# LayerNorm statistics products inside weight pairs, pairwise squares, and up pairs finished with rows from ScalarE, in an eight-core hybrid encoder layer

## The chip, the cores and the metric

One Trainium2 chip. One program runs on all 8 cores, each on its own 128 of the 1024 frames, with no exchange between them. The metric is the device time in microseconds of the slowest core. TensorE (PE) does the matmuls, VectorE (DVE), ScalarE (ACT) and GpSimd (POOL) the rest, SyncE (SP) issues the weight loads.

## The reference, cut to what matters

```python
def _layer_norm(x, g, b):
    mu = jnp.mean(x, axis=-1, keepdims=True)
    var = jnp.mean(jnp.square(x - mu), axis=-1, keepdims=True)
    return (x - mu) * lax.rsqrt(var + LN_EPS) * g + b

def _conv_ffn(x, w_up, conv_w, conv_b, w_down):
    a, g = jnp.split(x @ w_up, 2, axis=-1)
    a = causal_depthwise_conv3(a, conv_w) + conv_b
    return (jax.nn.gelu(a) * g) @ w_down

h = hybrid_mixer(x)                       # three branches, gates, one output projection (wo)
x1 = layer_norm(alpha * x + h)            # LayerNorm 0
x2 = layer_norm(alpha * x1 + cross_attention(x1, mem))   # LayerNorm 1
out = layer_norm(alpha * x2 + conv_ffn(x2))              # LayerNorm 2
```

D_MODEL is 1024, D_FF 2816, everything is float32. The change touches LayerNorm 0, LayerNorm 1 and the first four of the 22 column pairs of the product with w_up.

## The kernel before, in words

**Tiling.** A core holds its tokens transposed: 8 tiles (k) of 128 channels by OWN = 130 tokens (128 of its own and 2 halo tokens ahead of them, which the convolution needs). Weights come in slots of 1 MB, each 8 tiles of 128 rows by 256 columns. One slot makes one *pair*: two groups (f = 0, 1) of 8 matmuls (k = 0 to 7), each group into its half of one PSUM bank. A float32 matmul has two records in the trace, so a pair of `pe_pair` or `pe_unscaled_pair` has 32 records. In the memory pairs (km, vm, vl; key and value products of the 256 memory tokens) operands are split into high and low parts, and a pair has 48 records.

**Order.** Each engine's program is written out by hand, and semaphores tie them. The stretch around the change goes, on PE: four pairs `km`, four pairs `wo` (mixer output), `vm` 0 to 2, four pairs `xq`, the cross attention, four pairs `xo`, 22 pairs `up`, four pairs `down`. SP loads the slots (L1237) into 14 homes in SBUF, in order of use, each as soon as the pair that used the home before is done. `up` and `down` pairs rotate over PSUM banks 4 to 7, so pair `up` 4 waits (`wait_banks`) until DVE has emptied the bank of pair `up` 0.

**LayerNorm 0 (which = 0).** DVE evicts each `wo` pair into RT (L1919) and adds it into LNT (L937, L939), which counts `added`. PE runs pair `vm` 0, then `pe_mean` (L925: a product of LNT with ones, whose result, the mean in every row, goes to bank 0). DVE subtracts it from RT in two halves (L952), ACT loads the Sqrt table (L990) and squares each half into SQ (L993), DVE sums the 8 tiles of SQ with one `reduce_sum` (L945) behind the second half. PE runs pair `vm` 1, then `pe_variance` (L930, into bank 1), then `vm` 2. DVE adds epsilon (L960), ACT takes the root (L1009), DVE the reciprocal with one Newton step (L962 to L966), DVE and POOL multiply one half of RT each (L980), DVE scales tiles 0 to 3 (L971), ACT tiles 4 to 7 (L1015) into XF, which the `xq` pairs read.

**LayerNorm 1 (which = 1) and the unscaled up pairs.** The same steps, with the first four `up` pairs on PE meanwhile. These (UNSCALED = 4, `pe_unscaled_pair`, L535) don't wait for the LayerNorm: they multiply CG, the uncentred sum with the gain applied (ACT writes its tiles 0 to 6, L1003, DVE tile 7, L1926), and two more columns that give the product with the bias and with minus the gain. `pe_mean` stands between pairs 0 and 1, `pe_variance` between 1 and 2, and behind pair 3 PE transposes XF (`pe_turn_residual`, L1115). DVE then masks the halo columns of XF (L1024) and finishes each unscaled pair by itself: a copy of the two columns (L2001), both halves times rstd (L2002, L2003), plus mean times the column (L2004, L2005), plus the other column and times the halo mask ONEM (L2006), then the three convolution taps (L2010, L2012), ACT's Gelu (L1518), and the product with the gate half (L2019), which empties the bank. The other 18 pairs (L518) multiply XF.

```python
            for i, m in enumerate(STAGE_PAIRS["up"]):
                if i == 1:
                    pe_mean(pe, 1, OWN)
                elif i == 2:
                    pe_variance(pe, 1, OWN)
                if i == UNSCALED:
                    pe_turn_residual(pe)
```

Of the kernel before, what the change touches and what calls it, by code (L numbers as in the profile page):

```python
# [21 lines left out]
ALU = mybir.AluOpType  # L22
# [229 lines left out]
def hybrid_layer(nc, xT, x_own, memT, w_slots, w_ff, b_ff, b_cols, su_bias, valid_u, valid_k, fox_halo_mask,  # L252
                 ca_mask, ca_halo_mask, halo_on, g_row, b_row, back_count, lam_re, lam_im, log_dt, b_re, b_im, c_re, c_im,
                 ssm_d, rel, rel_halo, conv, ln_cols, cum_scratch, out):
    with ExitStack() as ctx:
# [81 lines left out]
        CG, ONEM = at("CG", 35.5, KD * (OWN + 2)), at("ONEM", 61.25, OWN)  # L337
# [35 lines left out]
        def raw_piece(q):  # L373
# [49 lines left out]
        gained = sem("ln1_gained")  # L423
# [98 lines left out]
        def pe_unscaled_pair(pe, m):  # L522
# [4 lines left out]
            for f in range(2):  # L527
                for k in range(KD):
# [6 lines left out]
                    mm = pe.matmul(dst[:, f, :], w[:, c0:c0 + P], cg[:, k, :], start=(k == 0), stop=(k == KD - 1))  # L535
            mm.then_inc(pair_done, 1)
# [419 lines left out]
        def dve_ln_end(dve, which, x, y, w, chain):  # L956
# [11 lines left out]
            ln_normalise(dve, which, x, w, 0).then_inc(ln["normed0"], 1)  # L968
            dve.wait_ge(ln["normed0"], 1)
            for k in range(4):  # L970
                sc = dve.tensor_scalar(y[:, k, :], x[:, k, :], ln_col(which, 0, k), ln_col(which, 1, k), ALU.mult,  # L971
                                       ALU.add)
            sc.then_inc(ln["scaled0"], 1)
# [9 lines left out]
        def pool_ln_end(pool, which, x, w):  # L983

            pool.wait_ge(lns[which]["rstd"], 1)
            ln_normalise(pool, which, x, w, 1).then_inc(lns[which]["normed"], 1)
# [24 lines left out]
        def act_ln_scale(act, which, x, y, w):  # L1011
            ln = lns[which]
            act.wait_ge(ln["normed"], 1)
            for k in range(4, KD):
# [238 lines left out]
        def _(pool):  # L1253
# [96 lines left out]
            pool_ln_end(pool, 0, rt, OWN)  # L1350
# [781 lines left out]
```

## Time and profile before

| what | value |
|---|---|
| time, median of 3 runs (lowest to highest) | 611.44 us (611.07 to 667.85) |
| time of the profiled execution | 610.51 us |
| its span on the slowest core (core 7) | 608.7 us |
| spans of cores 0 to 7 | 606.6, 607.0, 606.7, 606.7, 605.0, 607.2, 607.8, 608.7 us |
| mean granted TensorE clock of cores 0 to 7 | 0.994, 0.992, 0.994, 0.991, 0.995, 0.992, 0.994, 0.989 |
| busy on core 7 | PE 97%, weight loads 91%, DVE 56%, ACT 33%, POOL 15% |

The time is the profiled execution's own, 1.8 us more than the span of its slowest core, which runs from the first to the last instruction. PE is busy nearly all the time, so the time can fall in two ways: PE gets less work, or the stretches in which it waits or runs at a lower granted clock get shorter. 667.85 is one disturbed run of the three.

### The profile page before, as it was taken

The page shows a single profiled execution, that of the slowest core. Times are in us where ns is not written, and L with a number is a line of the kernel's source. Part 1 is how long each engine was busy: PE and PEld are TensorE (multiplying, and loading weights), DVE is VectorE, ACT ScalarE, POOL GpSimd, SP SyncE. Part 2 cuts the span into 40 slices and gives each one's busy share as a digit, 9 for nine tenths or more (in the row PEclk, how much of TensorE's full clock was granted, in tenths as well). Part 3 has the DMA queues.
Part 4 walks back from the last instruction along what each step waited for, and adds up shares of the span by engine and source line. Part 5 has one row for each costly group of instructions (what it writes and reads, how often), then busy time and mean ns, then how long its engine had stood idle before and what let it go on. Part 6 is the DMA issues. An engine that isn't in the chain of part 4 may idle for free.

```text
span 608.7 us, 11818 instructions; the slowest of 8 cores (605.0 to 608.7 us)
## 1 busy us (share of the span) xinstructions
PE 588.6 (97%) x4907; PEld 554.2 (91%) x4907; DVE 338.0 (56%) x916; ACT 203.7 (33%) x410; POOL 92.9 (15%) x160
## 2 busy tenths in 40 slices
PE   6999999999999999999999999999999989999994
PEld 6989887899999999987888989999899979999994
DVE  2879992465767664123641636442612277546894
ACT  4638214212122211233552634330523232113670
POOL 3300000000044466302312620000101010000000
PEclk7999999999999999999999999999999998999999
DMA  7812212010210324599996865999584996999201
GB/s 221 243 51 93 72 26 114 0 70 3 67 40 34 105 74 144 166 303 310 305 341 220 285 209 165 312 342 338 174 289 144 301 331 238 285 293 307 82 1 36
DMA packets 19610, 108.56 MB, mean 178 GB/s; under 512 B 3346, under 2 KB 4914, under 8 KB 8420
## 3 DMA queue, kind: packets, MB, share of 16 engines
q1 hardware_dynamic: 15408, 97.01, 48.1%
q0 software_dynamic: 3568, 10.73, 6.6%
q8 instruction: 39, 0.64, 0.4%
q14 instruction: 15, 0.12, 0.1%
q10 hardware_dynamic: 580, 0.06, 0.1%
HBM read 107.23 MB, written 0.56 MB: 177 GB/s over the span
## 4 chain that ended last, share of the span: by engine, by line
PE 87%; issue 5%; DVE 3%; ACT 2%; DMA 1%; POOLq 0%; POOL 0%; DVEq 0%; SPq 0%
PE PS L518 29%; PE PS L596 17%; PE PS L604 13%; PE PS L1621 7%; PE PS L1140 5%; PE PS L555 4%; PE PS L791 2%; PE PS L805 2%; PE PS L638 1%; PE PS L853 1%; PE PS L579 1%; DMA RAW<-in_w_slots 1%; PE PS L675 1%; PE PS L688 1%; PE PS L857 1%
## 5 line engine op out<-in xcount | busy, mean ns | idle before, releaser
L518 PE MATMUL PS<-XF,RAW 128*128 128x130 f32 (+1 forms) x704 | 80.8, 278 | 2.6 <-DVE HP L2019 2.6
L518 PEld LDWEIGHTS PS<-XF,RAW 128*128 128x128 f32 x704 | 80.5, 194 | 3.0 <-DVE HP L2019 2.8
L596 PE MATMUL PS<-WH,XH 128*128 128x256 f32 x280 | 80.3, 287 | 0.0
L596 PE MATMUL PS<-WL,XH 128*128 128x256 f32 x280 | 78.6, 281 | 0.0
L596 PE MATMUL PS<-WH,XL 128*128 128x256 f32 x280 | 78.5, 281 | 0.0
L518 PE MATMUL PS<-XRES,RAW 128*128 128x130 f32 x512 | 60.0, 276 | 0.0
L518 PEld LDWEIGHTS PS<-XRES,RAW 128*128 128x128 f32 x512 | 58.3, 190 | 1.2 <-issue 1.0
L596 PEld LDWEIGHTS PS<-WH,XH 128*128 128x128 f32 x280 | 52.8, 188 | 2.3 <-ACT VC L617 0.4
L596 PEld LDWEIGHTS PS<-WL,XH 128*128 128x128 f32 x280 | 52.7, 188 | 0.0
L596 PEld LDWEIGHTS PS<-WH,XL 128*128 128x128 f32 x280 | 52.7, 188 | 0.0
L604 PE MATMUL PS<-XH,WH 128*128 128x512 f32 (+1 forms) x128 | 46.6, 364 | 0.0
L604 PE MATMUL PS<-XH,WL 128*128 128x512 f32 (+1 forms) x128 | 46.0, 360 | 0.0
L604 PE MATMUL PS<-XL,WH 128*128 128x512 f32 (+1 forms) x128 | 46.0, 359 | 0.0
L899 DVE CUSTOM_DVE_ANT_0 SB<-PS,MB 128x1024 f32<-128x1024 f32 (+1 forms) x16 | 16.4, 1025 | 32.5 <-PE PS L791 17.2
L497 DVE TENSOR_TENSOR WKL<-RAW,WKH 128x1024 fp32r<-128x1024 f32 x16 | 18.9, 1221 | 17.5 <-ACT WKH L490 17.4
L604 PEld LDWEIGHTS PS<-XH,WH 128*128 128x128 f32 x128 | 24.1, 188 | 3.3
L604 PEld LDWEIGHTS PS<-XH,WL 128*128 128x128 f32 x128 | 24.1, 188 | 2.8
L604 PEld LDWEIGHTS PS<-XL,WH 128*128 128x128 f32 x128 | 24.1, 188 | 2.7
L739 POOL TENSOR_TENSOR YG<-T 128x130 f32<-128x130 f32 x16 | 7.7, 479 | 122.7 <-DVE T L704 122.6
L1178 DVE TENSOR_TENSOR WDL<-RAW,WDH 128x1024 fp32r<-128x1024 f32 (+1 forms) x24 | 25.8, 1128 | 0.0
L1140 PE MATMUL PS<-WDH,HPH 128*128 128x256 f32 x88 | 25.0, 284 | 0.0
L1518 ACT ACTIVATE GL<-CV 128x128 f32<-128x128 f32 x22 | 6.8, 310 | 54.1 <-DVE CV L2012 54.1
(386 smaller groups left out, 1270.5 us busy)
## 6 DMA issues: line engine op xcount, KB each, us to landing
RAW<-in_w_slots SPq DMA_DIRECT2D x87, 1024.0 KB, 7.8
XRAW<-in_xT SPq DMA_DIRECT2D x8, 513.0 KB, 8.6
MB<-cum_scratch POOLq DMA_DIRECT2D x8, 512.0 KB, 16.2
MB<-in_rel POOLq DMA_DIRECT2D x8, 320.0 KB, 8.4
RAW<-in_w_slots SPq DMA_DIRECT2D x8, 128.0 KB, 9.9
MRAW<-in_memT POOLq DMA_DIRECT2D x1, 1024.0 KB, 19.0
XRES<-in_x_own POOLq DMA_DIRECT2D x1, 520.0 KB, 6.7
GROW<-in_g_row POOLq DMA_DIRECT2D x1, 512.0 KB, 10.2
```

Of the source, the lines that this page charges most:

```text
L497: dve.tensor_tensor(WKL[HOME[n]][:, c], RAWS[HOME[n]][:, c], WKH[i % 2][:, c].bitcast(F32), ALU.subtract).then_inc(mem_lo, 1)
L518: mm = pe.matmul(dst[:, f, t], w[:, c0:c0 + P], x[:, k, t], start=(k == 0), stop=(k == nk - 1))
L555: pe.matmul(bank(block_bank(b))[:, 0:256], x_[:, k, P * b:P * b + P], w0_slice(w_, k), start=(k == 0 and x_ is xh and w_ is wh), stop=False)
L596: mm = pe.matmul(dst[:, 0:256], x_[:, k, p0:p0 + P], w_(q)[:, w], start=(k == 0 and x_ is xh and w_ is wh), stop=(k == KD - 1 and x_ is xl ...
L604: mm = pe.matmul(dst[:, 0:n], w_(q)[:, w], x_[:, k, p0:p0 + n], start=(k == 0 and i == 0), stop=(k == KD - 1 and i == 2))
L739: pool.tensor_tensor(YG[:, g:g + OWN], t4(0), t4(1), ALU.add).then_inc(yadd, 1)
L791: mm = pe.matmul(PS[:, c0:c0 + w], q[r, p, HALO:OWN], keys[r, p, k0 + c:k0 + c + w], start=True, stop=(kind != "fox" or not last))
L805: mm = pe.transpose(turn_bank(u, g)[:, i * P:(i + 1) * P], src[:, col:col + P], IDN[:, :])
L899: dve.tensor_tensor_reduce(prob_tile(u)[:, 0:n], PS[:, c0:c0 + n], bias, 1.0, LOWEST, ALU.add, ALU.max, MX[:, b:b + 1]).then_inc(s_sum, 1)
L1140: mm = pe.matmul(dst, hp_tile(x, k), w, start=(k == 0 and i == 0), stop=(k == FF_TILES - 1 and i == 2))
L1178: dve.tensor_tensor(WDL[HOME[q // 2]][:, c0:c0 + w], raw_piece(q)[:, 0:w], WDH[d % WD_RING][:, 0:w].bitcast(F32), ALU.subtract).then_inc(w ...
L1621: mm = pe.matmul(dst[:, f, :], a, b, start=(k == 0 and t == 0), stop=(k == KD - 1 and t == 2))
```

## The change

It does five things. `pe_mean` and `pe_variance` are issued inside a pair, not behind it: for LayerNorm 0 between the two groups of `vm` 0 and of `vm` 1; for LayerNorm 1 behind (f = 0, k = 7) of `up` 0 and behind (f = 1, k = 2) of `up` 1. In LayerNorm 0 ACT's table load, squares and root are put ahead of its evictions, and DVE's sum of squares ahead of its weight split. The squares are summed by `tensor_tensor` adds in place: one for each half behind its square, then two more. The Newton step has one instruction less and two are `scalar_tensor_tensor`. In LayerNorm 1 DVE normalises both halves, and POOL does nothing; ACT scales tiles 0 to 3 and DVE tiles 4 to 7. For the unscaled pairs ACT copies the two columns and builds, for each group, a row UR = mean times one column plus the other, into a double buffer, one pair ahead; DVE multiplies both groups by rstd at once into UX, adds UR, and masks only two halo columns. ACT loads the Gelu table right behind the root.

```diff
-        def pe_unscaled_pair(pe, m):
+        def pe_unscaled_pair(pe, m, within=None):
...
                     mm = pe.matmul(dst[:, f, :], w[:, c0:c0 + P], cg[:, k, :], start=(k == 0), stop=(k == KD - 1))
+                    if within and (f, k) == within[1]:
+                        within[0](pe, 1, OWN)
             mm.then_inc(pair_done, 1)
...
-        def dve_ln_add_squares(dve, which, x2):
+        def dve_ln_add_squares(dve, which, x2, chain):
 
-            dve.wait_ge(lns[which]["squared"], 2)
-            dve.reduce_sum(LNT[:, 3 * OWN:4 * OWN], x2.rearrange("p k t -> p t k"),
-                           AXX).then_inc(lns[which]["added"], 1)
+            for h in range(2):
+                dve.wait_ge(lns[which]["squared"], h + 1)
+                chain(dve.tensor_tensor(x2[:, 4 * h:4 * h + 2, :], x2[:, 4 * h:4 * h + 2, :],
+                                        x2[:, 4 * h + 2:4 * h + 4, :], ALU.add))
+            chain(dve.tensor_tensor(x2[:, 0:2, :], x2[:, 0:2, :], x2[:, 4:6, :], ALU.add))
+            dve.tensor_tensor(LNT[:, 3 * OWN:4 * OWN], x2[:, 0, :], x2[:, 1, :],
+                              ALU.add).then_inc(lns[which]["added"], 1)
...
             chain(dve.reciprocal(t(2), t(1)))
-            chain(dve.tensor_tensor(t(3), t(2), t(2), ALU.mult))
+            chain(dve.scalar_tensor_tensor(t(3), t(2), -0.5, t(2), ALU.mult, ALU.mult))
             chain(dve.tensor_tensor(t(3), t(3), t(0), ALU.mult))
-            chain(dve.tensor_scalar(t(3), t(3), -0.5, 1.5, ALU.mult, ALU.add))
-            dve.tensor_tensor(t(2), t(2), t(3), ALU.mult).then_inc(ln["rstd"], 1)
+            dve.scalar_tensor_tensor(t(2), t(3), 1.5, t(2), ALU.add, ALU.mult).then_inc(ln["rstd"], 1)
             dve.wait_ge(ln["rstd"], 1)
...
+        def dve_ln_end_early_rows(dve, x, y, w, chain):
+
+            dve_ln_rstd(dve, 1, w, chain)
+            dve.tensor_tensor(LNT[:, 3 * OWN:4 * OWN], LNT[:, 2 * OWN:3 * OWN], bank(0)[:, 0:OWN],
+                              ALU.mult).then_inc(lns[1]["rstd"], 1)
+            for h in range(2):
+                ln_normalise(dve, 1, x, w, h).then_inc(lns[1]["normed"], 1)
+            dve.wait_ge(lns[1]["normed"], 2)
+            dve_ln_scale(dve, 1, x, y, w, 1)
...
+        def act_up_rows(act, i):
+
+            m = STAGE_PAIRS["up"][i]
+            wait_pair(act, m)
+            act.activation(up_shift(i), pair_out(m, OWN + 2)[:, :, OWN:OWN + 2], ACT.Copy).then_inc(up_rows, 1)
+            act.wait_ge(up_rows, 3 * i + 1)
+            if i == 0:
+                act.wait_ge(lns[1]["rstd"], 2)
+            for f in range(2):
+                act.activation(ur[:, i % 2, f, :], LNT[:, 3 * OWN:4 * OWN], ACT.Identity,
+                               bias=up_shift(i)[:, f, 0:1], scale=up_shift(i)[:, f, 1:2]).then_inc(up_rows, 1)
...
@@ scalar
             for j, m in enumerate(STAGE_PAIRS["vm"]):
+                if j == 0:
+                    act_ln_begin(act, 0, rt, sq, OWN)
+                elif j == 1:
+                    act_ln_sqrt(act, 0, OWN)
                 after_pair(m)
...
             act_ln_sqrt(act, 1, OWN)
+            act.activation(WARM[:, :], DC[:, 5:6], ACT.Gelu_apprx_tanh)
+            act_up_rows(act, 0)
             act_ln_scale(act, 1, rt, xf, OWN)
+            act_up_rows(act, 1)
...
                                ACT.Gelu_apprx_tanh).then_inc(gelu_done, 1)
+                if i + 2 < UNSCALED:
+                    act_up_rows(act, i + 2)
...
@@ tensor
-            def memory_pair(m):
+            def memory_pair(m, between=None):
...
                 for f in range(2):
+                    if f and between:
+                        between(pe, 0, OWN)
...
-                memory_pair(m)
-                if j == 0:
-                    pe_mean(pe, 0, OWN)
-                elif j == 1:
-                    pe_variance(pe, 0, OWN)
+                memory_pair(m, (pe_mean, pe_variance, None)[j])
...
-                if i == 1:
-                    pe_mean(pe, 1, OWN)
-                elif i == 2:
-                    pe_variance(pe, 1, OWN)
...
-                    pe_unscaled_pair(pe, m)
+                    pe_unscaled_pair(pe, m, {0: (pe_mean, (0, KD - 1)), 1: (pe_variance, (1, 2))}.get(i))
...
@@ vector
-            chain(dve.memset(ONEM[:, :], 1.0))
-            chain(TS(ONEM[:, 0:HALO], ONEM[:, 0:HALO], DC[:, 6:7], None, ALU.mult))
...
-                    if i == 0:
-                        chain(TT(mean, rstd, bank(0)[:, 0:OWN], ALU.mult))
-                    shift = MX[:, 4 * (i % 2):4 * (i % 2) + 4].rearrange("p (f c) -> p f c", f=2)
-                    chain(dve.tensor_copy(shift, ps[:, :, OWN:OWN + 2]))
-                    TT(gate, ps[:, 1, HALO:OWN], rstd[:, HALO:OWN], ALU.mult)
-                    chain(TT(row, ps[:, 0, 0:OWN], rstd, ALU.mult))
-                    STT(gate, mean[:, HALO:OWN], shift[:, 1, 1:2], gate, ALU.mult, ALU.add)
-                    chain(STT(row, mean, shift[:, 0, 1:2], row, ALU.mult, ALU.add))
-                    chain(STT(row, row, shift[:, 0, 0:1], ONEM[:, :], ALU.add, ALU.mult))
+                    ps = pair_out(m, OWN + 2)[:, :, 0:OWN]
+                    both = ux[:, i % 2]
+                    row, gate = both[:, 0, :], both[:, 1, HALO:OWN]
+                    rstd = LNT[:, 2 * OWN:3 * OWN].unsqueeze(1).to_broadcast([P, 2, OWN])
+                    if i >= 2:
+                        dve.wait_ge(*emptied(m - 2))
+                    chain(TT(both, ps, rstd, ALU.mult))
+                    dve.wait_ge(up_rows, 3 * i + 3)
+                    chain(TT(both, both, ur[:, i % 2], ALU.add))
+                    chain(TS(row[:, 0:HALO], row[:, 0:HALO], DC[:, 6:7], None, ALU.mult))
...
-                    STT(hp[:, i, :], gate, shift[:, 1, 0:1], gl, ALU.add, ALU.mult).then_inc(pr_dve, 1)
+                    TT(hp[:, i, :], gl, gate, ALU.mult).then_inc(pr_dve, 1)
```

## Rows read from the trace of the kernel before

**Rows 1.** Who waited for whom, PE on core 7: total us, times, longest.

```profile
PE PS L518 <- DVE HP L2019: 2.6, 1, 2.6
PE PS L930 <- DVE LNT L945: 1.8, 2, 1.3
```

**Rows 2.** Windows, core 7: stretch; PE, PEld, DVE, ACT, POOL busy; granted clock, DMA, GB/s.

```profile
500.00:503.00 3.00, 0.43 (x3) 0.33 (x3) 2.38 (x10) 0.31 (x1) 0.00 (x0) 1.00 1.02 314
503.00:508.00 5.00, 5.00 (x33) 5.00 (x32) 4.23 (x16) 0.51 (x2) 0.00 (x0) 0.66 0.73 246
```

**Rows 3.** The same stretch on core 0.

```profile
503.00:508.00 5.00, 5.00 (x47) 5.00 (x47) 4.17 (x14) 0.51 (x2) 0.00 (x0) 1.00 1.02 326
```

**Rows 4.** Timeline of PE around the variance product of LayerNorm 0.

```profile
430.61 0.28 PE L1621 MATMUL PS<-WKL,MH 128*128 128x256 f32 x1
432.14 0.49 PE L930 MATMUL PS<-LNT,ONES 128*128 128x130 f32 x2 [1.25 <-DVE LNT L945]
...
432.59 0.28 PE L1621 MATMUL PS<-WKH,ML 128*128 128x256 f32 x1
```

**Rows 5.** Timeline of DVE in LayerNorm 0.

```profile
420.19 0.29 DVE L939 TENSOR_TENSOR LNT<-LNT 128x130 f32<-128x130 f32 x1
...
426.53 2.36 DVE L497 TENSOR_TENSOR WKL<-RAW,WKH 128x1024 fp32r<-128x1024 f32 x2
```

**Rows 6.** Timeline of PE over the unscaled up pairs.

```profile
483.41 3.76 PE L535 MATMUL PS<-CG,RAW 128*128 128x132 f32 x32
487.01 0.39 PE L925 MATMUL PS<-LNT,ONES 128*128 128x130 f32 x2
487.23 3.76 PE L535 MATMUL PS<-CG,RAW 128*128 128x132 f32 x32
...
491.87 7.37 PE L535 MATMUL PS<-CG,RAW 128*128 128x132 f32 x64
499.07 1.04 PE L1115 MATMUL PS<-IDN,XF 128*128 128x128 f32 x8
502.68 27.51 PE L518 MATMUL PS<-XF,RAW 128*128 128x130 f32 x229 [2.57 <-DVE HP L2019]
```

**Rows 7.** Timeline of ACT in LayerNorm 1.

```profile
484.56 1.28 ACT L990 ACT_TABLE_LOAD   x1
485.86 0.20 ACT L990 ACTIVATE WARM<-DC 128x1 f32<-128x1 f32 x1
488.16 1.24 ACT L993 ACTIVATE SQ<-RT 128x520 f32<-128x520 f32 x2 [2.10 <-DVE RT L952]
...
496.79 1.65 ACT L1015 ACTIVATE XF<-RT,LNC 128x130 f32<-128x130 f32 x4 [4.08 <-POOL RT L980]
```

**Rows 8.** Timeline of DVE in LayerNorm 1 and the first unscaled pair.

```profile
484.34 0.42 DVE L937 TENSOR_TENSOR LNT<-LNT,RT 128x260 f32<-128x260 f32 x1
484.80 0.30 DVE L939 TENSOR_TENSOR LNT<-LNT 128x130 f32<-128x130 f32 x1
487.43 1.30 DVE L952 TENSOR_TENSOR RT<-RT,PS 128x520 f32<-128x520 f32 x2 [2.34 <-PE PS L925]
...
492.07 0.30 DVE L960 TENSOR_SCALAR LNT<-PS 128x130 f32<-128x130 f32 x1 [0.58 <-PE PS L930]
...
495.00 0.70 DVE L980 TENSOR_TENSOR RT<-RT,LNT 128x520 f32<-128x520 f32 x1
495.74 1.88 DVE L971 TENSOR_SCALAR XF<-RT,LNC 128x130 f32<-128x130 f32 x4
...
498.48 0.23 DVE L1024 TENSOR_SCALAR XF<-XF,DC 128x8 f32<-128x8 f32 x1 [0.59 <-ACT XF L1015]
...
500.70 0.35 DVE L2010 TENSOR_SCALAR CV<-LNT,CONV 128x128 f32<-128x128 f32 x1
...
502.27 0.35 DVE L2019 SCALAR_TENSOR_TENSOR HP<-LNT,MX,GL 128x128 f32<-128x128 f32 x1 [0.38 <-ACT GL L1518]
```

**Rows 9.** Who waited for whom, SyncE's DMA queue, from 460 to 570 us.

```profile
SPq L1237 <- PE PS L518: 74.1, 20, 8.6
```

More of the change, by code:

```diff
@@ L336, in hybrid_layer @@
         WDL = {b: at(f"WDL{b}", RAW_KB[b], 2048, F32R) for b in sorted({HOME[q // 2] for q in DOWN_PIECES})}
-        CG, ONEM = at("CG", 35.5, KD * (OWN + 2)), at("ONEM", 61.25, OWN)
+        CG, UR = at("CG", 35.5, KD * (OWN + 2)), at("UR", 129.25, 2 * 2 * OWN)
+        UX = at("UX", 131.3125, 2 * 2 * OWN)
         CV, GL = at("CV", 62, 2 * QN), at("GL", 63, 2 * QN)
@@ L954, in dve_ln_begin, with dve_ln_rstd @@
                                   ALU.subtract).then_inc(ln["centred"], 1)
-        def dve_ln_end(dve, which, x, y, w, chain):
+        def dve_ln_rstd(dve, which, w, chain):
             ln = lns[which]
@@ L962, in dve_ln_end, with dve_ln_scale @@
             chain(dve.reciprocal(t(2), t(1)))
-            chain(dve.tensor_tensor(t(3), t(2), t(2), ALU.mult))
+            chain(dve.scalar_tensor_tensor(t(3), t(2), -0.5, t(2), ALU.mult, ALU.mult))
             chain(dve.tensor_tensor(t(3), t(3), t(0), ALU.mult))
-            chain(dve.tensor_scalar(t(3), t(3), -0.5, 1.5, ALU.mult, ALU.add))
-            dve.tensor_tensor(t(2), t(2), t(3), ALU.mult).then_inc(ln["rstd"], 1)
+            dve.scalar_tensor_tensor(t(2), t(3), 1.5, t(2), ALU.add, ALU.mult).then_inc(ln["rstd"], 1)
             dve.wait_ge(ln["rstd"], 1)
-            ln_normalise(dve, which, x, w, 0).then_inc(ln["normed0"], 1)
-            dve.wait_ge(ln["normed0"], 1)
-            for k in range(4):
+        def dve_ln_scale(dve, which, x, y, w, h):
+            for k in range(4 * h, 4 * h + 4):
                 sc = dve.tensor_scalar(y[:, k, :], x[:, k, :], ln_col(which, 0, k), ln_col(which, 1, k), ALU.mult,
                                        ALU.add)
-            sc.then_inc(ln["scaled0"], 1)
+            sc.then_inc(lns[which]["scaled0"], 1)
+        def dve_ln_end(dve, x, y, w, chain):
+            dve_ln_rstd(dve, 0, w, chain)
+            ln_normalise(dve, 0, x, w, 0).then_inc(lns[0]["normed"], 1)
+            dve.wait_ge(lns[0]["normed"], 1)
+            dve_ln_scale(dve, 0, x, y, w, 0)
+        def dve_ln_end_early_rows(dve, x, y, w, chain):
[6 more added lines that the diff above has]
+            dve_ln_scale(dve, 1, x, y, w, 1)
         def ln_col(which, c, k):
@@ L981, in ln_normalise, with pool_ln_end @@
                                      LNT[:, 2 * OWN:2 * OWN + w].unsqueeze(1).to_broadcast([P, 4, w]), ALU.mult)
-        def pool_ln_end(pool, which, x, w):
-            pool.wait_ge(lns[which]["rstd"], 1)
-            ln_normalise(pool, which, x, w, 1).then_inc(lns[which]["normed"], 1)
+        def pool_ln_end(pool, x, w):
+            pool.wait_ge(lns[0]["rstd"], 1)
+            ln_normalise(pool, 0, x, w, 1).then_inc(lns[0]["normed_high"], 1)
         def act_ln_begin(act, which, x, x2, w):
@@ L1012, in act_ln_scale @@
             ln = lns[which]
-            act.wait_ge(ln["normed"], 1)
-            for k in range(4, KD):
+            act.wait_ge(ln["normed" if which else "normed_high"], 1)
+            for k in (range(4) if which else range(4, KD)):
                 act.activation(y[:, k, :], x[:, k, :], ACT.Identity, bias=ln_col(which, 1, k),
@@ L1984, in _ @@
             dve_ln_begin(dve, 1, rt, OWN)
-            dve_ln_add_squares(dve, 1, sq)
-            dve_ln_end(dve, 1, rt, xf, OWN, chain)
+            dve_ln_add_squares(dve, 1, sq, chain)
+            dve_ln_end_early_rows(dve, rt, xf, OWN, chain)
             dve_ln_mask(dve)
```

22 lines of the change are left out of this document (10 added, 12 removed).

## The prediction

> **What bounds the kernel now.** I read four views, in this order. The waits of PE come first, since PE is busy 97% of the span: two kinds of its waits are what the change works on. They are 2.6 us before the first scaled up pair, released by the gate product that empties the bank of up pair 0, and 1.8 us in two waits before the variance products, the longer 1.3 us [rows 1].  Second, the windows around 503 us. On core 7 the granted clock is 1.00 up to 503 us, also while PE stands, and has a mean of 0.66 in the five us behind; core 0 keeps 1.00 over the same stretch. The level it fell to is the lower one, 1.2 GHz instead of 2.4. Core 7 issued 33 matmul records there and core 0 47 [rows 2, 3]. 14 records at the pitch of 0.1125 us (32 records between 483.41 and 487.01 [rows 6]) are 1.6 us; a stretch whose mean is 0.66 for 5 us has lost 1.7 us of full clock. So the wait costs core 7 not 2.6 but 4.3 us. Third and fourth, the timelines of PE and of ACT and DVE through the two LayerNorms, to see which instruction releases each wait and how early it could.
>
> The weights do not bind. SyncE waits 74.1 us for PE ahead of 20 loads between 460 and 570 us [rows 9]: a home comes free and the load goes out; PE never waits for one. If PE runs ahead by five us, so do the homes.
>
> **LayerNorm 0.** Pair vm 1's last record starts at 430.61 and the variance product at 432.14; the stream would have gone on 0.11 later, so it came 1.42 late, and its own records last 0.49 behind a wait where the mean product's last 0.39 [rows 4, 6]: 1.5 us in all. The change puts the mean product half a pair, 24 records or 2.7 us at the pitch above, ahead. The sum is ready at 420.48 [rows 5] and PE gets there at about 422. DVE centres, ACT squares (its table is now loaded ahead, while it waits for the pair), DVE adds: with the lengths worked out below for LayerNorm 1 (0.42 until DVE reads the bank, 1.30, 0.65, 1.2) the last add ends at about 425.6. The variance product stands in the middle of vm 1, at about 427.9, so it is 2 us early. It costs PE the same 0.22 us there as between pairs. On DVE the weight split of vm 2 (to 428.9 [rows 5]) now stands behind the adds and ahead of the epsilon; from 428.9 the root and Newton chain (2.8), one half normalised (0.7) and four scalings (1.9) end at 434.3, POOL and ACT with the other half at about 435, and xq reads them from 437 on. **Gain 1.5 us**; bounds 1.2 (the plain idle time) and 1.6.
>
> **LayerNorm 1, up to rstd.** The mean product comes behind 16 records of up 0: 483.41 + 16 x 0.1125 = 485.21. The sum it needs is ready at 484.80 + 0.30 = 485.10 [rows 6, 8]. That is close, 0.1 us, and the wait is now inside the pair: everything of PE is queued behind it. If the sum were late by what a semaphore takes, PE would lose 0.1. It stood at 487.01, so it moves by 1.8. DVE read the bank 0.42 behind its start: 485.63 now. Centring takes 1.30 with its halves 0.65 apart; the squares follow at 486.4 and 486.95, each 0.62 or so (1.24 for two), and end at 487.6. The first add of the first half (0.42, a 128x260 pass) is over by then; the others are 0.42 + 0.42 + 0.30 with 0.03 between [rows 7, 8]: 488.9. So the product of up 1, at 487.23 + 22 x 0.1125 = 489.71, finds it ready with 0.8 us to spare. PE's loss between up 1 and up 2 goes: up 2 started at 491.87, and without a wait it would at 487.23 + 34 x 0.1125 = 491.05. **Gain 0.8 us**; bounds 0.5 and 0.9.
>
> The table load of ACT hides ahead of this. It starts at 484.56, the next ACTIVATE at 485.86, 1.30 later [rows 7], and ACT is ready at 486.06, before the first half is centred at 486.3.
> By the Trainium skill (ScalarE: Activation LUTs, What ACT_TABLE_LOAD costs) each switch takes about 2.66 us, since about 1.38 us of drain follow the load. By that figure the squares would end at about 488.7 and the adds at 489.9, 0.2 us too late for the new place of the product, and the sum below would be 0.2 smaller. This trace shows 1.30 us up to the next instruction; the trace decides.
>
> DVE starts the epsilon 0.42 behind the product, at 490.13 instead of 492.07. From there to the normalisation it took 495.00 - 492.07 = 2.93; one pass of under 0.3 goes and two passes turn from 0.29 to 0.35: 2.8 us, rstd at 492.9 [rows 8].
>
> **LayerNorm 1, behind rstd.** DVE: mean times rstd 0.3 (493.2); both halves of RT, 0.70 each, where before POOL did one and ACT waited for POOL until 496.79 [rows 7] (1.35, to 494.55); four scalings 1.88 (496.45); two masks, 0.38 (496.85) [rows 8]. ACT meanwhile: the Gelu table from 490.8 to 492.1, under DVE's Newton step; the rows of pair 0 at 493.2, two passes of the form of the scalings (four in 1.65 [rows 7]), 0.9 us; four scalings behind them, to 495.75; the rows of pair 1 to 496.8. ACT ends ahead of DVE, so DVE alone sets the end.
>
> **The evictions.** For a pair: two 128x260 passes at 0.42 + 0.03, a halo mask of 0.23 + 0.03, then from the first tap to the gate product as before, 502.27 - 500.70 = 1.57, and the gate product at 0.29 instead of 0.35: 3.05 us. The price of the first pass, which reads PSUM with a broadcast rstd, is in no row; bounds are the SBUF pass of that size (0.42) and a half of 128x520 with PSUM (0.65) [rows 8]; I take 0.43. Pair 0's bank is empty at 496.85 + 3.05 = 499.9, PE goes on 0.06 later, at 499.95, instead of 502.68. PE itself ends the four pairs 0.8 earlier: transposes from 498.25, and their eight records end at 499.15 [rows 6]. A **wait of 0.8 us stays**; up 4 comes **2.7 us** earlier (which holds the 0.8 of the variance wait). Bounds: nothing is late and the wait is gone, 3.5; ACT's rows, queued ahead of its scalings, on DVE's path by a whole pair of passes and the first pass at 0.65, 1.5. The next evictions repeat every 3 us against 3.6 of a PE pair, so up 5 to up 7 wait for nothing; ACT's new passes, some 1.1 us for a pair, stand in a queue that waited over 3 us for each pair.
>
> **The clock.** A wait of 2.57 us preceded the fall on core 7; the wait of 1.25 us before the variance product preceded none [rows 2, 4, 6]. With 0.8 left I expect none: **1.7 us** more on core 7. Core 0, which had no fall there, gains only 4.2 and would stand at 606.6 - 4.2 = 602.4; core 7 at 608.7 - 5.9 = 602.8. They meet, so the slowest core still gains all of it. Lower bound of this term 0, upper 1.7.
>
> **Sum**, against the profiled execution's own 610.51 (span 608.7 and 1.8 around it): 1.5 + 2.7 + 1.7 = 5.9, which makes 604.6. The median of the runs, 611.44, is 0.9 above that execution, so 605.5 for a median. Nothing else of PE's work changes: it has the same number of products. Removing ONEM's two instructions and POOL's half in LayerNorm 1 is worth nothing by itself, since neither was ahead of anything that waited.
>
> **Rivals.**
> 1. *The clock falls anyway* on the core that ends last, because the remaining wait is enough or because the falls at the start decide which core is last. For it: not all cores with the same 2.6 us wait fell, so the fall isn't set by the wait alone. Against: nothing under 2.57 us brought one here. 611.44 - 4.2 = 607.2. Chance 0.2.
> 2. *The wait before up 4 stays long*, 2 us or more: ACT's row passes delay its scalings, DVE waits for the rows or the broadcast pass costs 0.65. For it: two engines now alternate on this chain. Against: ACT is 0.7 us ahead at the masks. Gain 1.5 + 1.5 and no or half a clock term: 608.0. Chance 0.13.
> 3. *The change does not do what it says in one place*: the product inside up 0 waits for its sum, the later steps shift, and the gain is LayerNorm 0's alone: 611.44 - 1.5 = 609.9. Chance 0.04.
> 4. *DVE becomes the bound over the unscaled pairs*, the case on the other side. Place: up 4 to up 7, each of which needs a bank emptied by an eviction. It costs something from an eviction of over 3.6 us; from 5.2 us it eats the gain (three more pairs by 1.6, and up 4 by 2), and at 6 us, twice my figure, up 4 is 0.2 us later than before and the three others 2.4 each: 611.44 - 1.5 + 0.2 + 7.2 = 617.3. For it: each eviction now has a wait for ACT inside. Against: the old eviction, with more passes, took 3.6. Chance 0.02.
> 5. *All waits go*, the one before up 4 too: 604.7 and below. I count it with the forecast, 0.61 together.
>
> **How the numbers follow.** Likeliest 605.5. The range goes from 604.0 (rival 5 with a quieter median) to 608.6 (rivals 1 and 2 inside) and leaves some 1.5 in 10 out. A measurement of this kernel can tell about 2% from no change, 12 us; all cases but a doubled version of rival 4 lie within: faster by over 2% 0.02, within 2% 0.96, slower by over 2% 0.02.
>
> **What would show it.** Right: PE has no wait before either variance product; DVE's epsilon of LayerNorm 1 starts some 2 us after the middle of up 1's span, 6.7 us behind the first unscaled record (it was 8.7); the wait before the first scaled pair is 0.5 to 1.1 us; no core shows a lower granted clock behind it. Wrong: an eviction pitch over 3.6 us, a wait inside up 0, ACT as releaser of a pass of DVE in the evictions, or a clock of under 1.00 around 500 us.

## The result, and the profile after

The changed kernel takes 604.93 us (median of 6 runs, 603.79 the fastest), the kernel before 611.32 in the runs beside it. The ratio is 0.990, with a 95% interval of 0.9886 to 0.9913: 6.1 us less, 5.3 to 7.0. Two of the six runs of each kernel were in a slower state (624 us and more); the medians hold them, the ratio doesn't. The profiled execution has spans of 600.8, 600.8, 603.1, 600.0, 600.4, 599.4, 600.8 and 600.7 us on cores 0 to 7. The forecast was 605.5 us.

Since the slowest core is another one now (core 2, before core 7), single times of two cores cannot be subtracted. The table takes, on each core, the time between the first TensorE records of fixed places in the timeline, and of these the median over the cores (for the kernel before, the last stretch is given apart for cores whose granted clock fell behind up 4 and for the others).

| stretch, us | before | after | less |
|---|---|---|---|
| start to first pair vm 0 | 417.6 | 417.8 | |
| vm 0 to the first xq pair (LayerNorm 0) | 19.46 | 17.79 | 1.67 |
| xq to up 0 | 45.03 | 44.96 | 0.07 |
| up 0 to up 4 (LayerNorm 1 and its pairs) | 19.26 | 15.76 | 3.50 |
| up 4 to the end, cores whose clock fell | 106.0 | | 1.7 |
| up 4 to the end, the others | 105.0 | 104.3 | 0.65 |

In the three middle stretches all eight cores agree within 0.04 us, in both kernels. The sum is 6.9 us for a core whose clock fell before, and 5.9 for one whose clock did not. The first stretch is where a run's slowest core is made: it ranges from 416.5 to 420.3 us after, so a single execution's slowest span says little to the microsecond.

The waits of PE on core 2, after (us in total, times, longest; the first lines belong to the kernel's start):

```profile
PE PS L642 <- ACT TJ L1458: 0.8, 1, 0.8
PE PS L1672 <- issue: 0.6, 1, 0.6
PE PS L809 <- DVE SB L921: 0.5, 2, 0.3
PE PS L1080 <- ACT QX L1501: 0.5, 1, 0.5
```

Neither line of [rows 1] has a counterpart: no wait before a variance product, none before up 4. The chain that ended last shows LayerNorm 0 on core 2 as PE alone:

```profile
420.49 2.87 PE PS L1672 x24
423.36 0.23 PE PS L929 x2
423.59 5.75 PE PS L1672 x48
429.34 0.23 PE PS L934 x2
429.57 8.63 PE PS L1672 x72
```

The two products stand between the halves of their pairs and cost 0.23 us each; where [rows 4] had 1.25 us of idle time there is none. A half of such a pair, 24 records, takes 2.87 us. The windows on core 7 behind up 4, beside [rows 2] (same columns):

```profile
500.00:505.00 5.00, 5.00 (x47) 5.00 (x46) 3.83 (x13) 0.89 (x4) 0.00 (x0) 1.00 1.01 400
```

47 records in 5 us at clock 1.00, where there had been 33 at 0.66. On no core does the granted clock fall between 20 us and the last pair.

PE's timeline over the unscaled pairs, core 2, after, to set beside [rows 6]:

```profile
483.00 1.96 PE L537 MATMUL PS<-CG,RAW 128*128 128x132 f32 x16
484.80 0.43 PE L929 MATMUL PS<-LNT,ONES 128*128 128x130 f32 x2
485.07 4.44 PE L537 MATMUL PS<-CG,RAW 128*128 128x132 f32 x38
489.35 0.39 PE L934 MATMUL PS<-LNT,ONES 128*128 128x130 f32 x2
489.57 8.49 PE L537 MATMUL PS<-CG,RAW 128*128 128x132 f32 x74
497.89 1.04 PE L1158 MATMUL PS<-IDN,XF 128*128 128x128 f32 x8
498.77 21.41 PE L520 MATMUL PS<-XF,RAW 128*128 128x130 f32 x190
```

The mean product's 0.43 us is 0.04 above a free one: it did wait for its sum, by that little. And the transposes run straight into up 4. The same stretch on DVE, beside [rows 8]:

```profile
489.77 0.29 DVE L968 TENSOR_SCALAR LNT<-PS 128x130 f32<-128x130 f32 x1 [1.20 <-PE PS L934]
...
492.43 0.29 DVE L993 TENSOR_TENSOR LNT<-LNT,PS 128x130 f32<-128x130 f32 x1
492.64 1.30 DVE L1005 TENSOR_TENSOR RT<-RT,LNT 128x520 f32<-128x520 f32 x2
493.98 1.12 DVE L979 TENSOR_SCALAR XF<-RT,LNC 128x130 f32<-128x130 f32 x4
495.29 0.37 DVE L1049 TENSOR_SCALAR XF<-XF,DC 128x8 f32<-128x8 f32 x2 [0.19 <-ACT XF L1040]
495.56 0.42 DVE L2042 TENSOR_TENSOR UX<-PS,LNT 128x260 f32<-128x260 f32 x1
...
498.32 0.29 DVE L2058 TENSOR_TENSOR HP<-GL,UX 128x128 f32<-128x128 f32 x1 [0.38 <-ACT GL L1565]
498.53 0.42 DVE L2042 TENSOR_TENSOR UX<-PS,LNT 128x260 f32<-128x260 f32 x1
```

The line that matters is L979. It is four scalings as in [rows 8], the same form and count, and takes 1.12 us instead of 1.88. The bank of up 0 is empty at 498.61, 0.16 before PE gets to up 4. An eviction repeats after 2.97 us (495.56 to 498.53). ACT's timeline, beside [rows 7]:

```profile
490.10 0.31 ACT L1034 ACTIVATE LNT<-LNT 128x130 f32<-128x130 f32 x1 [2.85 <-DVE LNT L968]
490.43 1.28 ACT L1557 ACT_TABLE_LOAD   x1
491.72 0.20 ACT L1557 ACTIVATE WARM<-DC 128x1 f32<-128x1 f32 x1
...
492.82 0.89 ACT L1068 ACTIVATE UR<-LNT,MX 128x130 f32<-128x130 f32 x2 [0.83 <-DVE LNT L993]
493.61 1.65 ACT L1040 ACTIVATE XF<-RT,LNC 128x130 f32<-128x130 f32 x4
```

With the Gelu table in place, ACT stands 0.8 us until DVE has the product that the rows need, and no table is loaded between the Gelu, Copy and Identity passes that follow.

### The profile page after: what moved, and what is told of

Its sections match the earlier page's. It is cut to its first block, busy times and chain, and to the rows that moved or that the text cites. A ratio compares the mean times of both kernels' runs of the same rounds, so it can differ in the third digit from the quotient of the medians.

```text
span 603.1 us, 11829 instructions; the slowest of 8 cores (599.4 to 603.1 us)
## 1 busy us (share of the span) xinstructions
PE 586.9 (97%) x4907; PEld 552.3 (92%) x4907; DVE 333.7 (55%) x907; ACT 208.0 (34%) x423; POOL 91.3 (15%) x159
## 4 chain that ended last, share of the span: by engine, by line
PE 91%; DVE 3%; DMA 2%; ACT 2%; SPq 1%; issue 1%; DVEq 0%
PE PS L520 31%; PE PS L600 17%; PE PS L608 13%; PE PS L1672 8%; PE PS L1183 5%; PE PS L537 2%; PE PS L795 2%; PE PS L809 2%; DMA RAW<-in_w_slots 2%; PE PS L642 1%; PE PS L857 1%; PE PS L583 1%; PE PS L679 1%; SPq L1283 1%; PE PS L692 1%; PE PS L861 1%
## 5 line engine op out<-in xcount | busy, mean ns | idle before, releaser
L520 PE MATMUL PS<-XF,RAW 128*128 128x130 f32 (+1 forms) x704 | 79.0, 275 | 0.0
L520 PEld LDWEIGHTS PS<-XF,RAW 128*128 128x128 f32 x704 | 78.9, 191 | 0.0
L1183 PE MATMUL PS<-WDL,HPH 128*128 128x256 f32 x88 | 24.9, 283 | 0.0
```

The costliest lines, as they stand in the source:

```text
L520: mm = pe.matmul(dst[:, f, t], w[:, c0:c0 + P], x[:, k, t], start=(k == 0), stop=(k == nk - 1))
L1183: mm = pe.matmul(dst, hp_tile(x, k), w, start=(k == 0 and i == 0), stop=(k == FF_TILES - 1 and i == 2))
```

## The experiments

Nine kernels ran, each compared with the kernel before by its ratio; beside it stand the stretches of its profiled execution, in us, as the median over its eight cores. "Wait before up 4" is the idle time of PE ahead of that record.

| kernel | ratio to before (95%) | vm 0 to xq | up 0 to up 4 | wait before up 4 | cores whose clock fell there |
|---|---|---|---|---|---|
| before | 1 | 19.46 | 19.26 | 2.6 | 5 of 8 |
| changed | 0.990 (0.9886 to 0.9913) | 17.79 | 15.76 | none | 0 |
| before, LayerNorm 0's part alone | 0.998 (0.9967 to 0.9995) | 17.80 | 19.25 | 2.6 | 7 |
| before, POOL's half on DVE | 0.999 (0.9977 to 1.0003) | 19.46 | 18.81 | 2.1 | 2 |
| before, ACT's rows alone | 0.999 (0.9975 to 1.0005) | 19.45 | 18.55 | 1.9 | 3 |
| changed, products at pair ends | 0.991 (0.9890 to 0.9923) | 17.79 | 16.79 | 0.8 | 0 |
| changed, reduction again | 0.989 (0.9869 to 0.9902) | 17.79 | 15.90 | none | 0 |
| changed, long wait | 0.997 (0.9956 to 0.9985) | 17.79 | 18.61 | 2.7 | 8 |
| changed, short wait | 0.992 (0.9900 to 0.9933) | 17.79 | 17.10 | 1.2 | 0 |
| changed, a POOL pass beside DVE | 0.989 (0.9874 to 0.9907) | 17.79 | 16.00 | under 0.2 | 0 |
| changed, POOL's half back | 0.990 (0.9879 to 0.9910) | 17.79 | 15.80 | none | 0 |

**LayerNorm 0 alone.**

```diff
-                memory_pair(m)
-                if j == 0:
-                    pe_mean(pe, 0, OWN)
-                elif j == 1:
-                    pe_variance(pe, 0, OWN)
+                memory_pair(m, (pe_mean, pe_variance, None)[j])
```

with the order of ACT and DVE around it as in the change.

> The kernel before with the part of the change in LayerNorm 0 alone: its two products inside pairs vm 0 and vm 1, and the order of ScalarE and VectorE that goes with it; the squares are still summed by one reduction, POOL still does its half. My theory: TensorE's stretch from the first record of vm 0 to the first of xq falls from 19.46 us to 17.80, as in the changed kernel, and nothing later moves; 1.7 us of the time. Rival (the pairwise adds are needed for it): the reduction ends at about 427.9, just when the product wants it, and 0.1 to 0.5 us of wait stay inside vm 1. Rival (the gain is LayerNorm 1's and the clock's alone): under 0.5 us.

Measured: 17.80 us, and the wait before LayerNorm 0's variance product is gone, with the reduction left as it was. The later stretches did not move. By the stretches the theory holds and both rivals fall. By the runs alone the gain is 1.2 us (0.3 to 2.0), which fits 1.7 and would not by itself exclude the second rival; up 4's wait was left, and the clock fell on 7 cores here against 5.

**POOL's half of LayerNorm 1 given to DVE, nothing else.**

```diff
             ln_normalise(dve, which, x, w, 0).then_inc(ln["normed0"], 1)
+            if which:
+                ln_normalise(dve, which, x, w, 1).then_inc(ln["normed"], 1)
...
-            pool_ln_end(pool, 1, rt, OWN)
```

> The kernel before with one edit: in LayerNorm 1 VectorE normalises both halves and POOL none. Theory A, from the two traces: VectorE's first scaling stood 0.78 us for POOL's pass (four scalings 1.88 us before, 1.12 in the changed kernel), so they take 1.12 again, although VectorE has 0.65 more to do; ScalarE's scalings start 0.4 us earlier since both halves are ready at 496.35 instead of 496.76, and the up 4 record comes 0.3 to 0.5 us earlier. Theory B (the 1.88 came from something else): the scalings keep 1.88, VectorE ends its part later than ScalarE and up 4 comes no earlier, 0.0 to 0.2 later.

DVE's timeline on core 6 of this kernel:

```profile
496.18 1.31 DVE L982 TENSOR_TENSOR RT<-RT,LNT 128x520 f32<-128x520 f32 x2
497.41 1.12 DVE L973 TENSOR_SCALAR XF<-RT,LNC 128x130 f32<-128x130 f32 x4
...
499.22 0.23 DVE L1026 TENSOR_SCALAR XF<-XF,DC 128x8 f32<-128x8 f32 x1 [0.42 <-ACT XF L1017]
```

The scalings fall to 1.12 us in the old kernel as well, as soon as no POOL pass runs beside them. Up 4 comes 0.45 us earlier, though DVE has one pass more: theory A. The second mask still waits 0.42 us for ACT, where [rows 8] has 0.59. The time itself cannot be told from that of the kernel before, here and in the next run: both intervals hold 1.

**ACT's rows alone**, built behind its scalings, with the new eviction on DVE (which waits for ACT's copy before it reads the bank).

```diff
             act_ln_scale(act, 1, rt, xf, OWN)
+            act_up_rows(act, 0)
+            act.activation(WARM[:, :], DC[:, 5:6], ACT.Gelu_apprx_tanh)
+            act_up_rows(act, 1)
```

> The kernel before with the evictions of the four unscaled pairs as in the changed kernel (ScalarE builds the rows, here behind its scalings) and nothing else. My theory: an eviction's pitch falls from 3.60 to about 3.0 us; the first waits for ScalarE's rows, at about 499.5, so the record of up 4 comes only about 0.5 us earlier than before (gap about 2.1 instead of 2.6 us), and the extra wait before up 7 goes. Time 0.5 to 0.8 us less, with falls of the clock as before. Rival (evictions are what held up 4): 1.1 us or more at up 4.

```profile
497.01 1.59 DVE L983 TENSOR_TENSOR RT<-RT,LNT 128x520 f32<-128x520 f32 x1
498.63 1.12 DVE L974 TENSOR_SCALAR XF<-RT,LNC 128x130 f32<-128x130 f32 x4
...
500.81 0.43 DVE L2028 TENSOR_TENSOR UX<-UX,UR 128x260 f32<-128x260 f32 x1 [0.32 <-ACT UR L1046]
...
503.43 0.29 DVE L2042 TENSOR_TENSOR HP<-GL,UX 128x128 f32<-128x128 f32 x1 [0.69 <-ACT GL L1542]
503.63 0.42 DVE L2026 TENSOR_TENSOR UX<-PS,LNT 128x260 f32<-128x260 f32 x1
```

ACT on the same core:

```profile
498.08 1.66 ACT L1018 ACTIVATE XF<-RT,LNC 128x130 f32<-128x130 f32 x4 [3.56 <-POOL RT L983]
```

Up 4 comes 0.71 us earlier, a little more than expected and less than the rival's 1.1. ACT is late twice, by 0.32 for the rows and by 0.31 for the Gelu (0.69 against the usual 0.38), because rows and table load stand behind its scalings. In the changed kernel both waits are gone: that is what their new order on ACT is worth. DVE's first line shows POOL again: its pass had started first, and here the normalisation itself takes 1.59 us instead of 0.70, with the scalings free.

The 0.71 us does not come from the cheaper eviction. In the kernel before, the first eviction starts with this pass:

```profile
498.93 0.16 DVE L2001 COPY MX<-PS 128x4 f32<-128x4 f32 x1
```

From there to the end of its gate product (502.62, [rows 8]) it takes 3.69 us, and here, from 500.06 to 503.72, it takes 3.66: the two waits cost what the passes save. What moved is the stretch ahead of it. The product of mean and rstd is now DVE's first pass behind rstd, and it reads PSUM; POOL starts beside it and is done sooner, so ACT's scalings begin 1.3 us behind rstd where [rows 7] and [rows 8] have 1.8, and the wait ahead of the second mask is gone. The later evictions do gain: one repeats after 2.97 us (503.63 to 506.60) instead of 3.60, and up 7 no longer waits on a core without a fall.

**The changed kernel with LayerNorm 1's products at the pair ends.**

```diff
+                if i == 1:
+                    pe_mean(pe, 1, OWN)
+                elif i == 2:
+                    pe_variance(pe, 1, OWN)
...
-                    pe_unscaled_pair(pe, m, {0: (pe_mean, (0, KD - 1)), 1: (pe_variance, (1, 2))}.get(i))
+                    pe_unscaled_pair(pe, m)
```

> The changed kernel with LayerNorm 1's two products at the pair ends again; all else as changed. The variance product comes 10 records, 1.12 us, later than in the changed kernel, and nothing else is late for it. My theory: the whole VectorE chain moves by 1.1 us and the record of up 4 by 1.0 (0.16 us of margin in the changed kernel), no wait before the variance product, no fall of the clock: 1.0 us more than the changed kernel. Rival (the mean product is what the chain hangs on): 1.8 us more.

Measured: up 4 1.03 us later, no fall, and only 0.05 us of wait inside the variance product (0.44 us for 0.39): its sum comes just in time. So the products' place inside the pairs is 1.0 of LayerNorm 1's 3.5 us, and the other 2.5 are there without it. Its ratio is 0.991 for 0.990, and the intervals overlap: the time does not show the 1.0 us, the stretches do.

**The changed kernel with the reduction again.**

```diff
-            for h in range(2):
-                dve.wait_ge(lns[which]["squared"], h + 1)
-                chain(dve.tensor_tensor(x2[:, 4 * h:4 * h + 2, :], x2[:, 4 * h:4 * h + 2, :],
-                                        x2[:, 4 * h + 2:4 * h + 4, :], ALU.add))
...
+            dve.wait_ge(lns[which]["squared"], 2)
+            dve.reduce_sum(LNT[:, 3 * OWN:4 * OWN], x2.rearrange("p k t -> p t k"),
+                           AXX).then_inc(lns[which]["added"], 1)
```

> The changed kernel with the squares of both LayerNorms summed by one reduction again. In LayerNorm 1 the reduction (2.05 us) starts behind the second square, at 487.3, and ends at 489.35, which is where the variance product's first record stands (489.35). My theory: the pairwise adds bought 0.8 us of slack and almost no time: a wait of 0.1 us or so inside up 1, up 4 later by 0 to 0.2 us, the time within 0.2 us of the changed kernel. Rival (the pairwise adds are a main part of the gain): 0.6 us or more at up 4.

```profile
488.42 0.49 PE L934 MATMUL PS<-LNT,ONES 128*128 128x130 f32 x2
```

Measured: up 4 0.14 us later and a variance product that waits 0.1 us inside its pair in LayerNorm 1 (0.49 us for 0.39). The time is not told apart from the changed kernel's. The pairwise adds and the earlier mean product do the same thing, each by itself: with either of them the sum is there when the product wants it, within 0.1 us.

**Two longer waits before up 4.**

```diff
                 if i == UNSCALED:
                     pe_turn_residual(pe)
+                    pe.wait_ge(*emptied(STAGE_PAIRS["up"][1]))
```

and in the second kernel, in place of that line:

```diff
+                    pe.wait_ge(conv_step, 5)
```

> The changed kernel with one more wait: pair up 4 waits until pair up 1's bank is empty too, which puts a wait of 2.8 us ahead of it, as long as that of the kernel before; nothing else. My theory (the fall of the clock follows that wait, on some cores): up 4 comes 2.8 us later, most cores show the lower granted clock just behind it, and the slowest core's time rises by 2.8 + 1.4 to 1.7, less what its cores without a fall leave: 4.0 to 4.5 us over the changed kernel. Rival (the fall came from something else that the change took away): 2.8 us more and no fall.

> The changed kernel with a shorter wait: up 4 waits until VectorE has done the first convolution tap of pair up 1, about 1.3 us behind where it starts in the changed kernel. My theory: 1.3 us more and no fall of the clock on any core, as with the 1.4 us before the first variance product in the kernel before. Rival (any stand of TensorE over a microsecond can bring a fall here): 1.3 us and a fall on two or more cores, 2.5 us or more in the time.

The same window on core 0 of the long wait, on core 1 of the long wait and on core 0 of the short one:

```profile
496.00:508.00 12.00, 9.31 (x71) 9.07 (x69) 9.22 (x29) 5.08 (x17) 0.00 (x0) 0.86 0.89 337
...
496.00:508.00 12.00, 9.32 (x57) 9.08 (x56) 9.05 (x29) 4.63 (x15) 0.00 (x0) 0.72 0.40 136
```

```profile
496.00:508.00 12.00, 10.82 (x97) 10.58 (x95) 9.59 (x31) 4.62 (x15) 0.00 (x0) 1.00 0.82 251
```

With the wait back, and everything else of the change in place, all eight cores fall to 1.2 GHz for a while. On four of them this begins behind up 4's first record, as in the kernel before, and on four already while PE waits, up to 0.7 us ahead of that record. Cores 1 and 3, where it begins earliest, stay low for twice as long. Core 1, while PE stands:

```profile
498.50:499.00 0.50, 0.00 (x0) 0.00 (x0) 0.31 (x2) 0.47 (x3) 0.00 (x0) 0.50 1.15 410
```

Up 4 to the end takes 106.0 us where the changed kernel has 104.3: 1.6 for a single fall, 3.0 for a long one (107.3). The time rises by 0.7% of 611, 4.3 us (the two intervals leave 2.6 to 6.0): 2.85 of a later up 4, and the clock. The short wait costs its 1.3 us and brings no fall on any core. Both theories for the clock term hold. The two long waits, here and in the kernel before, are for different things and of about one length, and both bring falls; the short one, at the same place, brings none. Which cores fall at the lengths between is not explained.

**A POOL pass that nobody needs, beside DVE's scalings.**

```diff
+            pool.wait_ge(lns[1]["normed"], 1)
+            pool.tensor_tensor(SX[:, 0:520], SX[:, 0:520], SX[:, 0:520], ALU.mult).then_inc(lns[0]["normed_high"], 1)
```

with a wait for it on ACT at up 4, long after.

> The changed kernel with one pass of POOL added that nobody needs (128x520 floats of a dead tile times themselves, 1.7 us), released when VectorE has normalised the first half in LayerNorm 1, so that it runs beside VectorE's scalings. Theory A (a POOL pass holds what VectorE's scalings need): the first scaling stretches from 0.34 to about 1.1 us, VectorE ends 0.75 later, and up 4 comes 0.6 later (0.14 of margin). Theory B (the two engines don't touch each other): the scalings keep 1.12 us for four and up 4 stays.

```profile
492.72 1.30 DVE L1005 TENSOR_TENSOR RT<-RT,LNT 128x520 f32<-128x520 f32 x2
494.06 1.73 DVE L979 TENSOR_SCALAR XF<-RT,LNC 128x130 f32<-128x130 f32 x4
495.71 0.36 DVE L1049 TENSOR_SCALAR XF<-XF,DC 128x8 f32<-128x8 f32 x2
```

```profile
493.50 1.44 POOL L1404 TENSOR_TENSOR SX<-SX 128x520 f32<-128x520 f32 x1 [25.04 <-DVE RT L1005]
```

Theory A: the scalings take 1.73 us, 0.61 more, until POOL has ended at 494.94. My size was too large: up 4 comes 0.24 us later, not 0.6. The first eviction starts only 0.33 later, since the rest of the delay falls into the time that DVE had stood for ACT before the masks anyway, and most of PE's margin of 0.16 goes too.

**The changed kernel with POOL's half back.**

```diff
-            for h in range(2):
-                ln_normalise(dve, 1, x, w, h).then_inc(lns[1]["normed"], 1)
-            dve.wait_ge(lns[1]["normed"], 2)
-            dve_ln_scale(dve, 1, x, y, w, 1)
+            ln_normalise(dve, 1, x, w, 0).then_inc(lns[1]["normed"], 1)
+            dve.wait_ge(lns[1]["normed"], 1)
+            dve_ln_scale(dve, 1, x, y, w, 0)
...
+            pool_ln_end(pool, 1, rt, OWN)
```

> The changed kernel with LayerNorm 1's second half normalised by POOL again, VectorE scaling tiles 0 to 3 and ScalarE tiles 4 to 7 as before; nothing else. My theory now: POOL's pass (1.7 us from rstd) holds VectorE's first scaling again, so that four of them take about 1.9 us instead of 1.12, and holds back ScalarE's scalings until about 494.2; the masks end about 0.6 us later and the record of up 4 comes 0.45 us later (0.1 to 0.15 us of margin), the time 0.3 to 0.5 more than the changed kernel. The recorded prediction's view (POOL's half is worth nothing by itself): 0.0. Rival (POOL is what kept the old chain late, 0.8 us and more): 0.8 or more.

```profile
491.95 0.29 DVE L993 TENSOR_TENSOR LNT<-LNT,PS 128x130 f32<-128x130 f32 x1
492.15 1.59 DVE L1004 TENSOR_TENSOR RT<-RT,LNT 128x520 f32<-128x520 f32 x1
493.79 1.12 DVE L979 TENSOR_SCALAR XF<-RT,LNC 128x130 f32<-128x130 f32 x4
```

```profile
492.00 1.19 POOL L1004 TENSOR_TENSOR RT<-RT,LNT 128x520 f32<-128x520 f32 x1 [24.10 <-DVE LNT L973]
```

My expectation missed. Up 4 comes 0.04 us later, not 0.45. POOL now starts first, while DVE is on the product that reads PSUM; its pass takes 1.19 us, and DVE's normalisation stands for it (1.59 instead of 0.70) where I had put the loss on the scalings. The two engines take turns, so 0.9 us of POOL's time replaces the 0.65 that DVE saves. Counted from the first record of up 0, DVE's scalings begin 0.29 us later and the first eviction only 0.13, since DVE had stood 0.19 for ACT there. ACT's scalings begin 0.5 us earlier than I had put them: they stand right behind its rows, and POOL's half is ready by then.

## Why the prediction was right, and where it was off

**LayerNorm 0, 1.5 us.** Shown: 1.67, by the changed kernel and by that part alone. The size is 0.17 short and lies outside the bounds (1.2 to 1.6). The prediction left a wait out, that of the first xq pair in the kernel before:

```profile
438.10 0.28 PE L1621 MATMUL PS<-WKL,MH 128*128 128x256 f32 x1
438.38 2.81 PE L518 MATMUL PS<-XF,RAW 128*128 128x130 f32 x23
436.33 1.90 DVE L971 TENSOR_SCALAR XF<-RT,LNC 128x130 f32<-128x130 f32 x4
```

The first xq record stands 0.28 us behind the last of vm 2, where the records before it are 0.12 apart. DVE's scalings into XF, which it reads, had ended at 438.23, when this record was due. That is 0.16 us of waiting; in the changed kernel they end more than 2 us ahead and the step is 0.12. With the 1.5 of the variance product it makes the 1.67. A reading was off as well, without harm: 24 records of such a pair last 2.87 us, not 2.7, as their pitch is 0.12.

**LayerNorm 1 up to rstd, 0.8 us and DVE two us earlier.** The variance product was forecast 6.30 us behind the first record of up 0 and stands at 6.35; the epsilon at 6.72, measured 6.77. The close wait inside up 0 came to the 0.04 us that was feared as 0.1.

**Behind rstd: the term that was mis-sized.** Forecast was that up 4 comes 2.7 us earlier and a wait of 0.8 stays. It comes 3.5 earlier, the far end of that bound, and no wait stays. Against the first record of up 0, the bank was to be empty at 16.5 us and is at 15.6. The steps show where the 0.9 arises: normalisation due at 9.8, measured 9.64; scalings to begin at 11.1, measured 10.98; their end at 13.0, measured 12.10; evictions 3.05, measured 3.05. So 0.76 of it is one row, and the rest are small steps ahead of it. I took the 1.88 us of [rows 8] as the price of four scalings. It was the price of four scalings beside a POOL pass, and the change removes that pass. The same four take 1.12 in the old kernel without POOL, and 1.73 in the new one with a POOL pass beside them. The sentence that POOL's half "is worth nothing by itself" was wrong for the kernel before (0.45 us at up 4) and right for the changed one (0.04), for a reason that I did not have. LayerNorm 0 keeps its POOL pass in the changed kernel, and there the same four scalings still take what they took before:

```profile
433.75 1.89 DVE L979 TENSOR_SCALAR XF<-RT,LNC 128x130 f32<-128x130 f32 x4
```

The prediction's end of these, 434.3 on a core whose vm 0 starts 1.33 us sooner, is met (435.64).

The trace of before held it. The view of that line gives the shortest, the median and the longest of its eight passes in ns:

```profile
L971 DVE TENSOR_SCALAR XF<-RT,LNC x8: 336/340/1120, 436.3 to 497.3; 128x130 f32<-128x130 f32 x8
```

Four passes of 0.34 us don't last 1.88; one of them, of 1.12, did.

By the Trainium skill (SBUF — State Buffer, SBUF: two separate sides), VectorE and GpSimd share one pair of ports as an exclusive lock: of a DVE pass in a two-port mode, or one with two SBUF inputs beside a GpSimd pass that reads SBUF, and a GpSimd pass, the one that starts first has it for its whole length, and the other is blocked. The traces agree in both orders, 0.70 to 1.59 us for the multiplication behind POOL and 1.12 to 1.73 for the scalings, but for some 0.15 us: with POOL's half back, POOL's pass ends at 493.19 and DVE's multiplication at 493.74, 0.55 behind it.

**The clock, 1.7 us.** Right in its mechanism, and shown by the long wait: put back, the fall comes back on all cores. Its size was 1.6 to 1.7 on a core that falls, against the changed kernel, as forecast. For the slowest core it was taken in full, since cores that fall and cores that don't were to meet; by stretches a core without a fall gained 5.9 and one with a fall 6.9, and the runs say 6.1. Part of the reason that the others gained 0.65 behind up 4 was not foreseen: in the kernel before, on core 0, the eviction of up 3 ended at 512.53,

```profile
512.18 0.35 DVE L2019 SCALAR_TENSOR_TENSOR HP<-LNT,MX,GL 128x128 f32<-128x128 f32 x1 [0.38 <-ACT GL L1518]
```

and up 7's first record stands at 512.59, 0.1 us behind its place, and the record behind it is late by another 0.1. Evictions every 3.6 us for pairs of 3.6 had no room. On cores whose clock fell, the slower pairs hid it. From up 4 to the first `down` record the cores without a fall take 64.66 us before, and all take 64.30 after: 0.36, of which 0.22 is up 7's and 0.10 the second record of up 4, which stands 0.21 behind the first where 0.11 is usual. The `down` pairs take the same in both kernels. The other 0.3 is the tail behind them, which takes 8.2 to 8.7 us on the cores of these two kernels.

**The table load.** ScalarE's switch took 1.28 us of load, the next pass started 1.29 to 1.30 behind the start of it, and both new places held. The 2.66 us a switch that the prediction cites from the Trainium skill (ScalarE: Activation LUTs, What ACT_TABLE_LOAD costs) were not seen here: in no trace does a pass that waits for nothing else start later than 1.30 behind the load, nor a load later than 0.02 behind a pass of 1.05 us.

**Rivals.** The clock falling anyway, the long wait, the change not doing what it says and DVE as the bound are all refuted by one row each of the profiled execution: no fall on eight cores, no wait before up 4, none inside the pairs, 2.97 us from eviction to eviction. That all waits go, put with the forecast as its near edge, is what happened. That the sum came out so close (5.9 forecast, 6.1 measured) is in part luck: one term was 0.8 too small and another 0.2, and against them the whole clock term was counted for a slowest core that only partly got it. For a core whose clock fell, the stretches give 6.9 where the sum had 5.9.

How the parts share LayerNorm 1's 3.5 us is best read step by step, core 7 before against core 2 after. From the first record of up 0 to the epsilon: 8.66 and 6.77 us, 1.89 less, of which the products' place is 1.0 (the run with the products at the pair ends) and the rest the variance wait. From the epsilon to DVE's first pass behind rstd: 2.93 and 2.66, the shorter Newton step. From there to the first pass of the first eviction: 3.93 and 3.13, 0.8 less, which POOL's pass and the order on ACT share. The eviction: 3.69 and 3.05, 0.64 less. Together 3.6, of which PE, now the later of the two, takes 3.5. The gains at up 4 of the two runs on the kernel before, 0.45 and 0.71, are no further parts to add: both come mostly from ACT's scalings, which start some 0.5 us sooner behind rstd in either run, and which the second mask waits for. Nor is the adds' part fixed: they make up for a late mean product, and with an early one they are worth 0.1. How ACT's order and POOL's absence divide the 0.8 no run shows alone.

## What to carry to other kernels

A product between two long accumulation groups costs its own 0.23 us in either place, so put it at the first place where its input is ready, not at the end of the block; then everything that hangs on its result moves up. A duration read from a trace is a price only if nothing beside it holds the engine: compare an instruction's mean with its own median before it goes into a sum. A gain at the end of a chain need not come from the part that was edited: the rows of the chain say where it arose. And an engine's wait that precedes a fall of the clock should be counted with the fall; shortening it in part may already remove that.

## What the runs showed of the hardware that I had not expected

- A POOL pass and a DVE pass with two SBUF inputs, or a DVE scaling pass, hardly overlap (by some 0.15 us): 1.59 us instead of 0.70, 1.73 instead of 1.12, and whichever started first goes first. The recorded length holds the standing time: POOL's 128x520 pass is 1.19 us where it starts first and 1.66 to 1.71 where DVE does.
- How often the granted clock fell to 1.2 GHz went with the wait of TensorE before it: on 0 of 8 cores at 1.2 us and below, on 3 of 8 at 1.9 and 2 of 8 at 2.1, on 12 of 16 at 2.6 and on 8 of 8 at 2.7. A single fall cost 1.6 us against the changed kernel. One execution stands behind each of the lengths from 1.9 to 2.1, so these are counts and no rule.
- The first 45 us decide which core is last. After the change, ScalarE's first pass into MAGS starts at 44.3 us on core 5 and at 48.0 on core 2, and pair vm 0 at 416.5 and 420.3: the difference is there early and stays. It is up to 4 us between the cores of one execution, more than any single part of this change.
